# Refilling ring chunks of the first MoE iteration in two half requests

## The diff under test

In the first iteration the chunks 8 to 13 and 16 to 23 (`HALVES`) are requested in two halves of 1 MB. The lower half of a pair is requested when TensorE is through with the lower half of the rows of the old pair (a new semaphore, `rows_used`), the upper half when the old pair is used up. TensorE waits for the lower half (`low_full`) before its first row block and for the upper (`ring_full`) halfway. The pieces of the last iteration use `low_full` for their first piece. A semaphore that nothing used (`att_mixed`) goes. All other requests stay whole.

```diff
--- before.py
+++ after.py
@@ -54,9 +54,10 @@
 
 
 EXTRA = 2
+FIRST_EXTRA = RING - EXTRA
+HALVES = [c for c in range(RING, ITER_CHUNKS) if not FIRST_EXTRA + RING <= c < 2 * RING]
 PIECES = {c: 2 for c in range(JOB_CHUNKS + IN_CHUNKS - 4, 2 * JOB_CHUNKS - 2)}
 PIECES.update({2 * JOB_CHUNKS - 2: 4, 2 * JOB_CHUNKS - 1: 4})
-FIRST_EXTRA = RING - EXTRA
 
 F32 = mybir.dt.float32
 F32R = mybir.dt.float32r
@@ -208,7 +209,9 @@
         w_out_full = [sem(f"w_out_full{b}") for b in range(2)]
         extra_full = [sem(f"extra_full{i}") for i in range(EXTRA)]
         ring_full = [sem(f"ring_full{s}") for s in range(RING)]
-        piece_full = {c: [sem(f"piece_full{c}_{i}") for i in range(PIECES[c] - 1)] for c in PIECES}
+        low_full = [sem(f"low_full{s}") for s in range(RING)]
+        rows_used = sem("rows_used")
+        piece_full = {c: [sem(f"piece_full{c}_{i}") for i in range(1, PIECES[c] - 1)] for c in PIECES}
         result_ready = sem("result_ready")
         pool_step, ident_ready, consts_ready, pads_ready = map(sem, ("pool_step", "ident_ready", "consts_ready", "pads_ready"))
         bias_one, bias_high, bias_rest, bias_mid, bias_split, bias_placed = map(
@@ -234,7 +237,7 @@
         gate_sig, gla_psum, gla_squared, gla_summed, gla_root, gla_normed = map(
             sem, ("gate_sig", "gla_psum", "gla_squared", "gla_summed", "gla_root", "gla_normed"))
         glaT_psum, glaT_ready = map(sem, ("glaT_psum", "glaT_ready"))
-        att_mixed, mix_psum, x1_ready = map(sem, ("att_mixed", "mix_psum", "x1_ready"))
+        mix_psum, x1_ready = map(sem, ("mix_psum", "x1_ready"))
         sq2, root2, rstd2 = map(sem, ("sq2", "root2", "rstd2"))
         mix_high_ready, mix_low_ready, mix_units_used = map(sem, ("mix_high_ready", "mix_low_ready", "mix_units_used"))
         att_low_ready, gla_low_ready, gate_applied = map(sem, ("att_low_ready", "gla_low_ready", "gate_applied"))
@@ -314,7 +317,7 @@
                 sp.dma_start(w_buf[g], w_in[0, :, c:c + GROUP].rearrange("(k p) n -> p k n", p=P))\
                     .then_inc(w_in_full[g], 16)
 
-            def fill(buf, full, quad, c, piece=None):
+            def fill(buf, full, quad, c, piece=None, pieces=1):
 
 
                 job, r = divmod(c, JOB_CHUNKS)
@@ -329,7 +332,7 @@
                     src = moe_w_out[0, bass.ds(quad * EPI + 2 * job + e, 1), rows, :]
                     src = src.rearrange("a (p b) d -> p a (b d)", b=ROWS_OUT)
                 if piece is not None:
-                    width = CHUNK_F // PIECES[c]
+                    width = CHUNK_F // pieces
                     cols = slice(piece * width, (piece + 1) * width)
                     buf, src = buf[:, cols], src[:, :, cols]
                 sp.dma_start(buf.rearrange("p (a f) -> p a f", a=1), src).then_inc(full, 16)
@@ -338,7 +341,11 @@
                 fill(ring[:, slot, :], ring_full[slot], quad, c)
 
             def fill_piece(slot, quad, c, i):
-                fill(ring[:, slot, :], ring_full[slot] if i == PIECES[c] - 1 else piece_full[c][i], quad, c, i)
+                full = low_full[slot] if i == 0 else ring_full[slot] if i == PIECES[c] - 1 else piece_full[c][i - 1]
+                fill(ring[:, slot, :], full, quad, c, i, PIECES[c])
+
+            def fill_half(slot, quad, c, half):
+                fill(ring[:, slot, :], ring_full[slot] if half else low_full[slot], quad, c, half, 2)
 
             def fill_extra(i):
                 fill(extra[i], extra_full[i], 0, FIRST_EXTRA + i)
@@ -421,6 +428,15 @@
                     if first and FIRST_EXTRA + RING <= c < 2 * RING:
                         continue
 
+                    if first and c in HALVES:
+                        if c % 2 == 0:
+                            sp.wait_ge(rows_used, HALVES.index(c) // 2 + 1)
+                            for e in range(2):
+                                fill_half((c + e) % RING, quad, c + e, 0)
+                            sp.wait_ge(chunks_used, c - RING + 2)
+                            for e in range(2):
+                                fill_half((c + e) % RING, quad, c + e, 1)
+                        continue
                     if static(it, ITERS - 1) and c in PIECES:
                         if c % 2 == 0:
                             sp.wait_ge(chunks_used, it * ITER_CHUNKS + c - RING + 2)
@@ -1451,12 +1467,20 @@
 
             def row_arrived(it, c, b, count):
 
+                if static(it, 0) and c in HALVES and b == 0:
+                    pe.wait_ge(low_full[c % RING], 32 if c >= 2 * RING and c % RING < FIRST_EXTRA else 16)
+                    return
+                if static(it, 0) and c in HALVES and b == count // 2:
+                    arrived(it, c, True)
+                    return
                 pieces = PIECES[c] if static(it, ITERS - 1) and c in PIECES else 1
                 if b * pieces % count:
                     return
                 i = b * pieces // count
-                if i < pieces - 1:
-                    pe.wait_ge(piece_full[c][i], 16)
+                if pieces > 1 and i == 0:
+                    pe.wait_ge(low_full[c % RING], 48 if c % RING < FIRST_EXTRA else 32)
+                elif i < pieces - 1:
+                    pe.wait_ge(piece_full[c][i - 1], 16)
                 else:
                     arrived(it, c, static(it, 0))
 
@@ -1489,6 +1513,8 @@
                                             start=False, stop=(k == KD - 1), skip_group_check=True)
                             if b == ROWS_IN - 1 and n == 3 and (e == 0 or k < KD - 1):
                                 ins.then_inc(chunks_used, 1)
+                            if static(it, 0) and b == 0 and n == 3 and e == 1 and c + RING in HALVES:
+                                ins.then_inc(rows_used, 1)
                         if k == KD - 1:
 
                             ins.then_inc(hidden_psum, 1)
@@ -1531,6 +1557,8 @@
                                         skip_group_check=True)
                         if b == ROWS_OUT - 1 and dh == 1 and (e == 0 or k < KD - 1):
                             ins.then_inc(chunks_used, 1)
+                        if static(it, 0) and b == 1 and dh == 1 and e == 1 and c + RING in HALVES:
+                            ins.then_inc(rows_used, 1)
                     if k == KD - 1:
 
                         ins.then_inc(y_psum, 1)
```

## The computation

```python
def moe_ffn(h, router_w, router_b, w_in, b_in, w_out, b_out):
    logits = (h @ router_w + router_b).astype(jnp.float32)
    top_val, top_idx = lax.top_k(logits, TOP_K)          # TOP_K = 4 of 32
    gates = jax.nn.softmax(top_val, axis=-1).astype(h.dtype)
    ...
    def expert_block(args):
        xblk, e = args
        hc = xblk @ w_in[e] + b_in[e]                    # 1024 x 2048
        glu, lin = hc[:, :D_FF], hc[:, D_FF:]
        glu = jnp.minimum(glu, SWIGLU_LIMIT)
        lin = jnp.clip(lin, -SWIGLU_LIMIT, SWIGLU_LIMIT)
        act = glu * jax.nn.sigmoid(SWIGLU_ALPHA * glu) * (lin + 1.0)
        return act @ w_out[e] + b_out[e]                 # 1024 x 1024

x = x + jnp.concatenate([o_gla, o_att], axis=-1) @ w_out
h2 = rms_norm(x, norm2_g).reshape(B * S, D)
y = moe_ffn(h2, router_w, router_b, moe_w_in, moe_b_in, moe_w_out, moe_b_out)
return x + y.reshape(B, S, D)
```

## Baseline

| what | value |
|---|---|
| median of 3 runs | 1057.53 us (1056.8 to 1058.33) |
| the profiled execution, its own time | 1056.91 us |
| its span | 1055.1 us |
| TensorE (PE) busy | 978.1 us, 93% |
| VectorE (DVE) busy | 251.6 us, 24% |
| ScalarE (ACT) busy | 146.3 us, 14% |
| moved by DMA | 424.93 MB, mean 403 GB/s |
| queue 1, share of 16 DMA engines | 96.2% |
| chain that ended last, PE / DMA | 48% / 40% |

### Profiler output for the unedited kernel

How to read it: one execution, slowest core, us unless ns; L and a number is a source line. 1 busy time by engine, 2 the same in 40 slices (tenths; PEclk the granted TensorE clock), 3 DMA queues, 4 the chain that set the end, 5 groups by cost and what they waited for, 6 DMA issues and landing times.

```text
span 1055.1 us, 11444 instructions
## 1 busy us (share of the span) xinstructions
PE 978.1 (93%) x4643; PEld 448.1 (42%) x4644; DVE 251.6 (24%) x485; ACT 146.3 (14%) x253; POOL 13.3 (1%) x32
## 2 busy tenths in 40 slices
PE   8999999999998999889979999889988998889987
PEld 7777744334433443343423443343423443344332
DVE  5677622122211321130201321131202221131102
ACT  5767401010101010000101010100101010100101
POOL 3100000000000000000000000000000000000000
PEclk9999999999999999999999999999999999999999
DMA  8566998999999999999999999999999999999996
GB/s 299 174 239 261 430 393 359 429 429 428 427 427 427 429 428 428 430 429 428 427 429 428 429 427 430 429 429 427 428 429 428 429 428 430 429 427 427 425 421 259
DMA packets 42817, 424.93 MB, mean 403 GB/s; under 512 B 6093, under 2 KB 8354, under 8 KB 17698
## 3 DMA queue, kind: packets, MB, share of 16 engines
q1 hardware_dynamic: 42770, 424.52, 96.2%
q10 hardware_dynamic: 16, 0.00, 0.0%
HBM read 422.87 MB, written 1.05 MB: 402 GB/s over the span
## 4 chain that ended last, share of the span: by engine, by line
PE 48%; DMA 40%; issue 3%; DVE 3%; SPq 2%; ACT 1%; POOL 1%; POOLq 0%; DVEq 0%; ACTq 0%
PE bank L1487 24%; DMA ring<-in_moe_w_in_dram 21%; DMA ring<-in_moe_w_out_dram 19%; PE bank L1529 11%; PE bank L1440 4%; PE bank L1555 3%; PE bank L1363 2%; SPq L335 2%; PE bank L1190 1%; DMA ring<-in_w_in_dram 1%; PE bank L1346 1%; DVE split_parts L776 1%; SPq L392 1%; PE bank L1500 0%; ACT split_parts L518 0%
## 5 line engine op out<-in xcount | busy, mean ns | idle before, releaser
L1487 PE MATMUL bank<-ring,area 128*64 128x512 f32 x2016 | 447.5, 601 | 30.2 <-DMA ring<-in_moe_w_in_dram 30.2
L1487 PEld LDWEIGHTS bank<-ring,area 128*64 128x64 f32 x2016 | 152.4, 138 | 317.7 <-issue 317.1
L1529 PE MATMUL bank<-ring,area 128*64 128x512 f32 x1024 | 228.5, 596 | 19.2 <-DMA ring<-in_moe_w_out_dram 17.8
L1529 PEld LDWEIGHTS bank<-ring,area 128*64 128x64 f32 x1024 | 75.0, 137 | 151.9 <-issue 140.3
L1099 DVE TENSOR_SCALAR area<-bank 128x512 f32<-128x512 f32 x32 | 21.9, 686 | 452.7 <-PE bank L1487 452.7
L1119 DVE TENSOR_TENSOR acc<-bank,acc 128x512 f32<-128x512 f32 x60 | 41.5, 692 | 262.1 <-PE bank L1555 262.1
L738 ACT ACTIVATE area<-bank 128x512 f32<-128x512 f32 x32 | 19.1, 597 | 570.0 <-PE bank L1487 570.0
L1440 PE MATMUL bank<-area 128*128 128x128 f32 x512 | 70.5, 302 | 13.6 <-DVE area L1083 13.6
L1440 PEld LDWEIGHTS bank<-area 128*128 128x128 f32 x512 | 67.6, 213 | 25.8 <-issue 23.1
L1190 PE MATMUL bank<-split_parts 128*128 128x512 f32 x288 | 68.7, 394 | 2.9 <-DVE split_parts L776 2.9
L1190 PEld LDWEIGHTS bank<-split_parts 128*128 128x128 f32 x288 | 53.3, 188 | 15.1 <-DVE split_parts L776 3.5
(11 more groups left out here) (195 smaller groups left out, 350.5 us busy)
## 6 DMA issues: line engine op xcount, KB each, us to landing
ring<-in_moe_w_in_dram SPq DMA_DIRECT2D x122, 2048.0 KB, 26.9
ring<-in_moe_w_out_dram SPq DMA_DIRECT2D x60, 2048.0 KB, 23.3
ring<-in_w_in_dram SPq DMA_DIRECT2D x5, 2048.0 KB, 10.3
ring<-in_moe_w_in_dram SPq DMA_DIRECT2D x8, 1024.0 KB, 26.4
ring<-in_w_out_dram SPq DMA_DIRECT2D x2, 2048.0 KB, 7.6
area<-in_moe_w_in_dram SPq DMA_DIRECT2D x2, 2048.0 KB, 22.5
ring<-in_moe_w_out_dram SPq DMA_DIRECT2D x4, 1024.0 KB, 26.0
ring<-in_moe_w_out_dram SPq DMA_DIRECT2D x8, 512.0 KB, 22.3
```

Of the source, the lines that this page charges most:

```text
L1487: ins = pe.matmul(bank[n][64 * e:64 * e + 64, :], xeT[a][:, k, 64 * e:64 * e + 64], chunk(c + e, first)[:, f:f + GROUP], start=False, stop ...
L1529: ins = pe.matmul(bank[6 + dh][64 * e:64 * e + 64, :], actT[:, k, 64 * e:64 * e + 64], ring[:, (c + e) % RING, f:f + GROUP], start=False, ...
```

## Timing with the edit

The edit hardly moved the run time (-0.27%).

| | before | after |
|---|---|---|
| median, runs side by side | 1057.72 us (1056.52 to 1058.36, 10 runs) | 1054.73 us (1053.6 to 1055.42, 10 runs) |
| ratio, 95% interval | | 0.9973 (0.9964 to 0.9981) |
| span of the profiled execution | 1055.1 us | 1053.2 us |
| DMA packets | 42817 | 44833 |

The kernel became 3.0 us faster. In the page after, TensorE is busy for 6.7 us less (978.1 before). Its instruction count is 4611 against 4643; as the program has lost no matmul, these are records missing from the trace, and no gain is read from this line.

The account below looks back on a forecast made before the run. The DMA stream was taken to set the end past the front. Holes of 2.1 and 4.2 us, less 2.3 us staying, regain 4.0 us; less a new 0.9 us hole, 3.1 us remain: 1054.5 us, range 1053.2 to 1056.3.

Parts of the forecast that it names:

- The DMA stream bounds the kernel, and only it counts: Past the front, DMA sets the end at 428 GB/s (340 to 1000 us); time falls only by closed holes.
- The stream regains 4.0 us up to chunk 16: First iteration, holes at 143:148 and 174:180 us: 6.3 us in all, less 2.3 us that stays.
- a rest of 2.3 us: Hole left ahead of chunk 16: queue dry near 172.9 us, data flowing again from about 175.2 us.
- the first hole's 2.1 us: At 143:148 us: slot 0 freed at 140.2 instead of 143.7 us, before the queue empties, closes it, 2.1 us.
- the queue runs dry 2.1 us earlier: Ahead of chunk 16: with the first hole closed, the queue empties near 172.9 instead of 175.0 us.
- Data flow about 2 us after the rows are free: Second hole: first two down rows done at 173.2 us, data of the half requests from about 175.2 us.
- A new hole of 0.9 us ahead of the second iteration's chunk 8: Earlier chunks end at 253.6 us, but its request at 252.48 us delivers from about 254.5 us; costs 0.9 us.
- A few tenths for the smaller requests: On the split chunks: requests of half size may cost a few tenths in rate.
- The way to a slower time: Half-size requests lose 7% over 14 split chunks (69 us of stream), 4.8 us, giving 1059.3 us; chance of slower 0.04.

## Looking back

### Why the prediction was right, and where its steps were not

The weights come in chunks of 2 MB, which stand in pairs (16/17 is chunks 16 and 17 of the first iteration). Before the change the DMA stream had two holes in the first iteration: 249 GB/s at 143 to 148 us, and 128 GB/s at 174 to 180 us, ahead of chunk 16. Moments "after the first `up`" count from the first matmul on the weights of the experts (136.68 us before, 137.21 after); the lead is what DMA has moved by such a moment beyond the kernel before.

The measured cause: from the second iteration on the DMA stream sets the end (428 GB/s without a gap from 340 to 1000 us, before and after), so the kernel ends earlier by about what the stream is ahead when the first iteration is over. Laid over each other at the first `up`, the stream of the changed kernel is 1.15 to 1.24 MB ahead late in the run, 2.7 to 2.9 us at 428 GB/s; the medians differ by 3.0 us (ratio 0.9973, interval 0.9964 to 0.9981). The lead is made by the early lower halves of chunks 16 to 21: with these three pairs alone in halves, the kernel was 3.4 us faster (interval 2.2 to 5.1 us) and its stream 1.22 MB ahead.

- *The DMA stream bounds the kernel, and only it counts.* Right. TensorE does the same work at the same distances for 175 us from the first `up`, and behind the first transfer of weights that it had to wait for it went on 1.9 us sooner (199.6 against 201.6 us).
- *The stream regains 4.0 us up to chunk 16.* The size was nearly right: 43 us after the first `up` the lead is 1.66 MB, 3.9 us. The forecast was the sum of both holes, 6.3 us, less a rest of 2.3 us, that is, the first hole's 2.1 us plus 1.9 us of the second. That split is wrong as a cause. The stream has to resume where TensorE frees half of chunk 8, whose place chunk 16 takes, whatever it did earlier. With only 16/17 in halves the first hole stayed open, and the lead at that point was 1.58 MB all the same; with all but 16/17 in halves the first hole closed, the second grew, and the time did not change (ratio 0.9998). The prediction did say that the queue runs dry 2.1 us earlier, which is why its sum came out.
- *Data flow about 2 us after the rows are free.* Right. The lower halves of 16/17 were requested at 173.81 us, and the rate is low in 174 to 176 us (279 GB/s) and near full from 176 us (422 GB/s). The Trainium skill's page "DMA: Bandwidth & Descriptors", section "Anatomy of one DMA — SWDGE (gpsimd) path", gives a DMA a fixed part of about 2.0 us, fitted on requests by GpSimd, and puts most of it behind the last byte. The 2 us here lie ahead of the full flow of data, on SyncE's requests, so the two figures are not of the same thing, and their being alike confirms nothing.
- *A new hole of 0.9 us ahead of the second iteration's chunk 8.* This step failed: the hole did not come. In 252 to 258 us the rate was 421 GB/s, and from 103 to 125 us after the first `up` the lead only fell from 1.27 to 1.21 MB, 0.1 us. The stream arrived there less far ahead than the 4.0 us forecast, because it had lost time already in a dip that the forecast did not have: 311 GB/s in 180 to 183 us, 0.8 us less data. Together with the smaller requests this dip took about as much as the hole that was forecast: 3.9 us of lead became 3.0 us (1.27 MB). Two errors of one size cancelled, so that the forecast of 1054.5 us against 1054.7 us measured is luck in this part. Whether a lead of 4.0 us would have met a hole at that request is open, as no run came there with so much.
- *Where the dip comes from* is inferred. The lower halves of 16/17 are 2 MB, 4.9 us of stream, and the upper halves were requested 4.3 us behind them, at 178.10 us, which fits a queue that runs thin near 180 us. The dip is there too in the second trace of the changed kernel (298 GB/s in 182 to 185 us) and with only chunks 16 to 21 in halves (330 GB/s in 180 to 183 us). But the DMA share in the dip is 0.98 (0.93 in the second trace), so the engines were hardly idle: packets of 8 KB took up to 2.0 us there, against 0.3 us in full flow; and no run requested the upper halves sooner.
- *What was left out.* The sum looked at chunk 16 and then at the second iteration, and not at the requests between. The request for chunk 20 was nearly just in time before: it left 59.2 us after the first `up`, and a lead above about 1.3 us meets it (0.51 to 0.54 MB, 1.2 to 1.3 us, was left behind it in the two kernels that requested it whole). With 16/17 alone in halves the stream lost 0.7 MB at 197 to 201 us and the kernel was 1.4 us faster; 18/19 in halves as well did not help (1.6 us faster, the same lead); with 20/21 too, that request left 3.4 us earlier and the whole gain was there. So the half requests of 20/21 are needed as much as those of 16/17, which the prediction did not say. Those of 18/19 saved 0.2 MB, 0.5 us, of lead (1.36 against 1.16 MB at 54 us after the first `up`); no run leaves out only these, so what they carry of the final gain is not shown.
- *A few tenths for the smaller requests.* Right in size by the stream, which was 0.12 MB, 0.3 us, behind with all fourteen chunks in halves but none early. The time does not settle it (ratio 1.0004, interval 0.9996 to 1.0013, medians 0.85 us apart). The way to a slower time that was named, 7% less rate on the split chunks, did not come: the rate was 422 against 428 GB/s, 1.4%.

Left open: whether the split of chunks 8 to 13 does harm. Without it the stream was as far ahead late in the run (1.22 against 1.24 MB), while the median was 3.4 us below the kernel before, against 3.0 and 2.7 us with the full change; the intervals overlap.

### What to carry to other kernels

Where a stream of transfers sets the end and its queue runs dry more than once, do not add up the holes: behind the last one only the moment of its request counts, and time won ahead of it is lost in it. Once the last hole shrinks, follow the lead through every later request up to where the compute engine starts to wait for data; each has its own spare time (here about 1.3 us at the request for chunk 20, which held the gain at 1.4 to 1.6 us until it too left 3.4 us earlier), and the smallest caps the gain. A half request made early should also last until its other half can flow: here 4.9 us of data against a request 4.3 us later went with a dip of 0.8 us, so the 0.6 us to spare may be too little.

### What the runs showed that was not expected

- Halving a request of 2 MB (16 KB to each partition) costs little: 422 GB/s against 428.
- The start of the first `up` differed between executions by up to 2.6 us (136.58 to 139.19 us), and by 2.0 us between two executions of one kernel. Distances from that matmul were steady to about 0.01 us for the next 102 us, so the traces had to be laid over each other there before differences of 1 us in the stream could be read.
- Behind that they were not steady: 32 matmuls at the start of the second iteration took 5.56 us in five traces and 4.03 us in the other three, one of them of the changed kernel, whose other trace has 5.56 us. In the kernel before (5.56 us) the granted clock was 0.70 over 238.88 to 244.50 us, a mean of a stretch at 1.2 GHz and the rest at 2.4 GHz, after TensorE had been busy for 0.93 of 2.88 us; with only 16/17 in halves (4.03 us) it was 1.00, 2.4 GHz, after 1.26 of 3.20 us. The 1.5 us only moved TensorE's work, which then waited longer for the stream: by 345 us it had waited for weights for 3.0 us in the second trace of the changed kernel and for 1.2 us in the first, and from 103 to 125 us no lead changed by more than 0.06 MB.
